# Differential attention heads ahead of the plain ones, their root on GpSimd, q/k squares as two fp32r parts, and the forget gate inside the first query group

### What is the reference?

```python
def fox_attention(h, w_in, b_f, q_gain, k_gain, w_o):       # 16 heads of 64
    q, k, v, f_logit = jnp.split(h @ w_in, [d_, 2 * d_, 3 * d_], axis=-1)
    q = rms_norm(q.reshape(b_, s_, 16, 64), q_gain) * 64 ** -0.5
    k = rms_norm(k.reshape(b_, s_, 16, 64), k_gain)
    cum_f = jnp.cumsum(jax.nn.log_sigmoid(f_logit + b_f), axis=1)
    s = q @ k.T + cum_f[q] - cum_f[k]                       # causal
    return softmax(s) @ v @ w_o

def hybrid_attention_mixer(x, ...):                         # 8 plain heads, 4 differential ones
    qa, ka, va, qb, kb, vb = jnp.split(x @ w_in, ATTN_SPLITS, axis=-1)
    # qa, ka, qb, kb: rms norm over each 64 columns
    oa = dilated_mixture_attention(qa, ka, va, slopes[:8])
    # differential: p = softmax of two 64-wide score maps, values of width 128
    ob = (p[:, :, 0] - lam * p[:, :, 1]) @ vb
    ob = rms_norm(ob, b_sub_norm) * (1.0 - lam_init)
    return jnp.concatenate([oa, ob], axis=-1) @ w_out
```

### Which lines change?

The forget gate's two ring units move between tiles 3 and 4 of the first query group and write the other PSUM buffer. The squares of q and k are split by ScalarE (`SH`) and VectorE (`SL`), and two fp32r matmuls sum them where one float32 matmul did; the four tiles' sums stand at two places in the next group instead of four. In the hybrid attention the differential pairs come first (`SECOND`); their root moves to GpSimd, in fourteen dependent steps, and each is turned in a PSUM bank within the loop two pairs later. The output projection takes its row blocks in the new order, and no turn is inserted in it.

```diff
+
+SECOND = (4, 5, 6, 7, 0, 1, 2, 3)
 COMBINED = 4
+
+FINISHED = {True: (1, 2, 3, 4, 5, 6, 7, 8), False: (1, 2, 3, 5, 4, 6, 7, 8)}
...
-            return fox or i < COMBINED
+            return fox or i >= COMBINED
+
+        def tile_of(fox, i):
+
+            return i if fox else SECOND[i]
 
         def before(pair, a, b):
 
-            n = PAIRS + COMBINED
-            return a * min(pair, n) + b * max(pair - n, 0)
+            n = min(max(pair - PAIRS, 0), COMBINED)
+            return a * (pair - n) + b * n
...
                                 diagonal = TB[slot][:, SEG[qt + 1] - 128:SEG[qt + 1]]
                                 ins = pl.tensor_tensor(diagonal, diagonal, maskf[:, :], ALU.add)
                             ins.then_inc(bias_masked, 1)
+                        if not st["fox"] and i >= COMBINED:
+                            k = i - COMBINED
+                            v, y, t = pst[:, 0, :], RS[:, k % 2, :], pst[:, 1, :]
+                            pl.wait_ge(sub_summed, 4 * k + 4)
+                            pool_link(pl.tensor_scalar(v, SZ[:, k % 2, :], 1.0 / 128, EPS, ALU.mult, ALU.add))
+                            pool_link(pl.tensor_scalar(y.bitcast(I32), v.bitcast(I32), -0.5, RSQRT_SEED, ALU.mult, ALU.add))
+                            for step in range(3):
+                                pool_link(pl.tensor_tensor(t, v, y, ALU.mult))
+                                pool_link(pl.tensor_tensor(t, t, y, ALU.mult))
+                                pool_link(pl.tensor_scalar(t, t, -0.5, 1.5, ALU.mult, ALU.add))
+                                ins = pl.tensor_tensor(y, t, y, ALU.mult)
+                                if step < 2:
+                                    pool_link(ins)
+                            ins.then_inc(sub_root, 1)
...
+                        F(SH[:, t, :], WK[:, t, :], ACT.Copy).then_inc(qk_hi, 1)
+
                     for i in range(4):
                         c_end = c + 4
+                        if st["fox"] and i == 0:
+                            split_until(c + 3 + RING)
+                            act.wait_ge(f_neg, 1)
+                            F(piece[0:HEADS, 512:1024], piece[0:HEADS, 0:512], ACT.Exp).then_inc(f_exp, 1)
+                            c_end = c + 5
                         split_until(c_end + RING)
                         act.wait_ge(chunk_used, c_end)
...
+                            if t:
+                                square_hi(4 * q + t - 1, t - 1)
+                        square_hi(4 * q + 3, 3)
...
+                        if st["fox"] and i == 0:
+                            split_until(c - 1 + RING - 1)
+                            dve.wait_ge(chunk_used, c - 1)
+                            z, e_, w = (piece[0:HEADS, 512 * k:512 * k + 512] for k in range(3))
+                            m, p, zz, mn = accf[0:HEADS, 5120:5632], SG[0:HEADS, 0, :], SG[0:HEADS, 1, :], PR[0:HEADS, 0, :]
+                            TS(mn, PS[(g + 1) % 2][0:HEADS, 0, :], P("bf")[0:HEADS, :], None, ALU.add).then_inc(f_read, 1)
+                            dve.wait_ge(f_read, 1)
+                            link(TS(w, mn, -1.0, None, ALU.mult))
+                            TT(z, w, mn, ALU.min).then_inc(f_neg, 1)
+                            link(TS(m, mn, 0.0, None, ALU.min))
+                            c += 1
+                            split_until(c - 2 + RING)
+                            dve.wait_ge(f_exp, 1)
+                            log1p_half(w, e_, zz, p)
...
+                            dve.wait_ge(qk_hi, 4 * q + t + 1)
+                            TT(SL[:, t, :], WK[:, t, :], SH[:, t, :].bitcast(F32), ALU.subtract).then_inc(qk_lo, 1)
                         for p in range(2):
...
@@ -1080,16 +1132,14 @@
                     split_until(c + 8 + RING)
                 elif kind == "attend":
                     p0, fox = st["a"] // 2, st["fox"]
-                    for i in range(PAIRS + (2 if fox else 3)):
+                    for i in range(PAIRS + 2):
                         if 1 <= i < PAIRS:
                             pair_scores(p0 + i, i, fox, g, (0, 1))
                         if 3 <= i and not plain(fox, i - 3):
                             b = p0 + i - 3
-                            ot, sums = OT[:, b % 2, :, :], SZ[:, b % 2, :]
-                            dve.wait_ge(sub_summed, 4 * (i - 3 - COMBINED + 1))
-                            link(TS(st4[:, 4, :], sums, 1.0 / 128, EPS, ALU.mult, ALU.add))
-                            rsqrt(st4[:, 3, :], st4[:, 4, :], st4[:, 5, :])
-                            TT(ot, ot, st4[:, 3, :].unsqueeze(2).broadcast_to((128, 4, 128)), ALU.mult)\
+                            ot = OT[:, b % 2, :, :]
+                            dve.wait_ge(sub_root, i - 3 + 1)
+                            TT(ot, ot, RS[:, b % 2, :].unsqueeze(2).broadcast_to((128, 4, 128)), ALU.mult)\
                                 .then_inc(sub_normed, 1)
                         if 1 <= i <= PAIRS:
                             pair_sums(p0 + i - 1, i - 1, fox)
...
+                            STT(HL[:, k, :], attend_bank(5, g), gains[:, 6:7], HH[:, k, :].bitcast(F32),
+                                ALU.mult, ALU.subtract).then_inc(o_ready, 1)
                         if 1 <= i <= PAIRS:
                             b = p0 + i - 1
                             if b >= 1:
...
                 else:
-                    pe.wait_ge(combined, 4 * (i - COMBINED + 1))
...
+                    if r == 1 and not fox and 3 <= i < 3 + COMBINED:
+                        pe.wait_ge(o_ready, KT - 1 + FINISHED[fox][i - 3])
                     if r == 2 and pair >= 1:
...
-            def turn_pair(st, k):
-
-                pe.wait_ge(sub_normed, k - COMBINED + 1)
-                pe.wait_ge(s_ready, 4 * st["a"] + 8 * PAIRS)
+            def turn_pair(pair, i, fox, g):
+
+                pe.wait_ge(sub_normed, i + 1)
+                if plain(fox, i + 2):
+                    pe.wait_ge(pt_vec, before(pair + 2, 3, 1) + 1)
+                else:
+                    pe.wait_ge(pt_act, before(pair + 2, 2, 2) + 2)
                 for qt in range(4):
-                    mm = nc.tensor.transpose(attend_bank(k - COMBINED, st["g"])[:, 128 * qt:128 * qt + 128],
-                                             OT[:, (st["a"] // 2 + k) % 2, qt, :], ident[:, :])
+                    mm = nc.tensor.transpose(attend_bank(5, g)[:, 128 * qt:128 * qt + 128],
+                                             OT[:, pair % 2, qt, :], ident[:, :])
...
+                    q = st["q"]
+
+                    def stat(gq, ts, idx):
 
                         def go():
-                            pe.wait_ge(qk_square, idx + 1)
-                            MM(PS[gq % 2][:, t, :], bones[:, :], WK[:, t, :], start=True, stop=True).then_inc(qk_stat, 1)
+                            for t in ts:
+                                pe.wait_ge(qk_lo, idx + t + 1)
+                                MM(PS[gq % 2][:, t, :], bonesr[:, :], SH[:, t, :], start=True, stop=False)
+                                MM(PS[gq % 2][:, t, :], bonesr[:, :], SL[:, t, :], start=False, stop=True).then_inc(qk_stat, 1)
...
+                    def forget(c=c, g=g):
+
+                        pe.wait_ge(bank_free, g)
+                        pe.wait_ge(h_ready, 8 * n)
+                        pe.wait_ge(lo_done, c + 3)
...
-                            r = c % RING
                             for i, (l, x) in enumerate(((wh[:, r, w], HH[:, k, :]), (wh[:, r, w], HL[:, k, :]),
                                                         (wl[:, r, w], HH[:, k, :]))):
-                                mm = MM(PS[g % 2][:, 0, :], l, x, start=(k == 0 and i == 0), stop=(k == KT - 1 and i == 2))
...
+
                     inserts = None
                     for i in range(6):
-                        ready = h_ready_at if i == 0 and not st["fox"] else None
+                        ready = h_ready_at if i == 0 else None
+                        with_forget = st["fox"] and i == 0
+                        if st["fox"] and i == 1:
+                            pe.wait_ge(f_read, 1)
                         if i < 4:
-                            group(c, g, KT, h_tile, ready, inserts)
-                            inserts = {2 + t: stat(g, t, 4 * (q + i) + t) for t in range(4)}
+                            group(c, g, KT, h_tile, ready, {3: forget} if with_forget else inserts,
+                                  skip_after=3 if with_forget else 99)
+                            inserts = {2: stat(g, (0, 1), 4 * (q + i)), 3: stat(g, (2, 3), 4 * (q + i))}
                         else:
                             if i == 5:
...
                             if k == KT - 1:
                                 return [(bank_free, ga + 1)]
-                            return [(o_ready, st["o"] - (KT - 1) + k + 1)]
+                            return [(o_ready, st["o"] - (KT - 1) + max(k + 1, KT - 2))]
...
```

(88 more changed lines are left out.)

46 lines of the change are left out of this document (19 added, 27 removed).

### What does the profiler show before the change?

One profiled execution on the slowest core, in us unless ns is written; L12 is line 12 of the kernel. 1 busy time (PEld: TensorE's weight loads), 2 busy tenths in 40 slices (PEclk: granted clock), 3 DMA queues, 4 the chain that ended last, 5 costly groups with the idle time before them and its releaser, 6 DMA issues. The chain is left out here.

```text
span 3098.6 us, 35854 instructions
## 1 busy us (share of the span) xinstructions
PE 3003.3 (97%) x13700; PEld 2433.7 (79%) x13700; DVE 1622.7 (52%) x2177; ACT 1111.1 (36%) x1476; POOL 140.7 (5%) x249
## 2 busy tenths in 40 slices
PE   6999989999999999999999999979999998999999
PEld 4888868888788887767888877667888877788887
DVE  7545566544563336675433355665535557655353
ACT  4322233322332223354432233454423337443241
POOL 0100001000010000031000000000000003000000
PEclk8999989999999999999999999999999999999999
DMA  7645516545363222242233222412232322232322
GB/s 278 226 157 181 186 48 204 196 143 165 106 214 105 95 95 93 82 156 83 88 96 101 95 88 68 145 58 94 95 102 88 102 89 75 75 102 98 100 91 72
DMA packets 100224, 366.81 MB, mean 118 GB/s; under 512 B 11088, under 2 KB 11520, under 8 KB 100112
## 3 DMA queue, kind: packets, MB, share of 16 engines
q1 hardware_dynamic: 76944, 277.08, 27.0%
q0 software_dynamic: 23168, 88.17, 8.5%
HBM read 363.03 MB, written 2.18 MB: 118 GB/s over the span
## 5 line engine op out<-in xcount | busy, mean ns | idle before, releaser
L724 DVE TENSOR_TENSOR wl<-raw,wh 128x1024 fp32r<-128x1024 f32 x501 | 612.3, 1230 | 1059.2 <-ACT wh L413 1057.6
L1247 PE MATMUL PS<-HH,wh 128*128 128x512 f32 x2488 | 983.1, 395 | 16.0 <-issue 5.6
L1247 PE MATMUL PS<-HH,wl 128*128 128x512 f32 x2488 | 971.5, 390 | 0.0
L1247 PE MATMUL PS<-HL,wh 128*128 128x512 f32 x2488 | 971.4, 390 | 0.0
L413 ACT ACTIVATE wh<-raw 128x1024 fp32r<-128x1024 f32 x501 | 523.6, 1055 | 1240.8 <-PE PS L1247 1183.3
L1247 PEld LDWEIGHTS PS<-HH,wh 128*128 128x128 f32 x2488 | 469.3, 189 | 121.7 <-issue 11.7
L1247 PEld LDWEIGHTS PS<-HL,wh 128*128 128x128 f32 x2488 | 469.4, 189 | 102.2 <-issue 5.7
L1247 PEld LDWEIGHTS PS<-HH,wl 128*128 128x128 f32 x2488 | 469.1, 189 | 98.4
L1247 PE MATMUL PS<-AH,wh 128*128 128x512 f32 x848 | 330.1, 389 | 4.5 <-DVEq L1173 3.2
L1247 PE MATMUL PS<-AH,wl 128*128 128x512 f32 x848 | 329.9, 389 | 0.0
L1247 PE MATMUL PS<-AL,wh 128*128 128x512 f32 x848 | 329.9, 389 | 0.0
(11 more groups left out here) (233 smaller groups left out, 2741.6 us busy)
## 6 DMA issues: line engine op xcount, KB each, us to landing
raw<-in_stream SPq DMA_DIRECT2D x501, 512.0 KB, 3.4
acc<-in_stream POOLq DMA_DIRECT2D x86, 512.0 KB, 4.7
piece<-in_stream POOLq DMA_DIRECT2D x42, 512.0 KB, 4.6
arena<-in_stream SPq DMA_DIRECT2D x16, 512.0 KB, 11.7
TBa<-negcum POOLq DMA_DIRECT2D x8, 640.0 KB, 5.2
TBa<-in_alibi POOLq DMA_DIRECT2D x8, 640.0 KB, 4.8
TBb<-negcum POOLq DMA_DIRECT2D x4, 640.0 KB, 4.4
piece<-negcum POOLq DMA_DIRECT2D x4, 640.0 KB, 5.6
```

What stands on the lines that cost most here:

```text
L724: TT(wl[:, r, :], raw[:, r, :], wh[:, r, :].bitcast(F32), ALU.subtract).then_inc(lo_done, 1)
L1247: mm = MM(PS[g % 2][:, j, :], l, x, start=(first and i == 0), stop=(last and i == 2))
```

### How fast was the old version?

| what | value |
|---|---|
| time, median of 3 | 3099.94 us (3099.0 to 3100.62) |
| profiled execution, its own time | 3100.42 us |
| span of the profile | 3098.6 us |
| PE busy | 3003.3 us, 97% |
| DVE busy | 1622.7 us, 52% |
| ACT busy | 1111.1 us, 36% |
| POOL busy | 140.7 us, 5% |
| mean granted TensorE clock | 0.987 of full speed |
| 2042.0 to 2075.2 us (last differential pairs): PE busy, granted clock | 19.52 us, 0.85 |
| 2035 to 2060 us: granted clock | 0.80 |

### What was predicted before the run?

TensorE, busy 97% of the span, was taken to bound the kernel. Gains of 13.9 (squares), 4.9 (gate) and 7 us (differential heads) made 26 us off 3099.9, so 3074 us, range 3063 to 3084.

### Faster or slower?

About level: a run takes 0.46% less time than it did.

The changed kernel takes 3085.74 us (median of 5, 3081.3 to 3085.96) against 3099.0 us (median of 5, 3097.46 to 3100.62): 13.3 us less, ratio 0.9954 with a 95% interval of 0.994 to 0.9969. The kernel became faster, by half of what was forecast, and the time lies outside the range of 3063 to 3084.

What follows compares the result with a forecast made beforehand.

Steps and rivals of the forecast that it cites:

- The squares: Query and key groups of both attentions: fp32r matmuls save 0.43 us on each of 32 sums, 13.9 us in all.
- The forget gate: Its 24 matmuls, placed behind four units of the query group, take 5.5 us instead of 10.3: 4.9 us less.
- The differential heads: Hybrid attention, differential pairs ahead of plain ones: 7 us gained, of 16 that this part could give.
- the empty tail: End of the hybrid attention's pair loop: plain pairs fill it, removing its two waits of some 5 us.
- the root: Differential heads: GpSimd's fourteen steps cost up to 6 us where VectorE took 2.2; VectorE may stand for it.
- the read of the turned tile: Hybrid attention's loop: this read now stands in the way of TensorE's transposes; no size given.
- The clock: Hybrid attention: granted at 0.80 to 0.85 during TensorE's waits before, it holds once plain pairs fill the tail.
- The way to slower: GpSimd's steps and bank waits cost 6 us in each of eight pairs, late sums 1 us per group: 3106 us; slower 0.02.
- The new bank waits: Pairs of the attention: together with GpSimd's steps they cost 6 us in each of eight pairs, in the slower case.
- the late sums: Groups of squares: they stall TensorE 1 us in each group in the slower case; otherwise expected ready in time.

### Why was the prediction half right: the projections gave 19 us and the new order of the pairs took 7 back?

The forecast was 3074 us, a gain of 26; measured were 3085.74 us, a gain of 13.3. The main cause of the difference is that putting the differential heads first, forecast to gain 7 us, cost about 7.

**The squares: right, in size too.** The argument was that a float32 sum of 512 columns holds TensorE 0.89 us and two fp32r matmuls 0.46, with VectorE and ScalarE keeping up. The hybrid projection, which holds sixteen sums and no gate, went from 134.17 to 127.24 us, 0.433 us a sum, and TensorE was busy for all but 0.5 us of it. For 32 sums that is 13.9 us, as forecast.

**The forget gate: right.** The step was that its 24 matmuls, which waited for the normed tiles, would run without a wait behind four weight units of the query group. They went from 10.3 to 5.44 us. The projection of the forgetting attention gave 12.2 us; less 6.9 for its squares, 5.3 belong to the gate and to the start of the group, where 4.9 were forecast.

**The differential heads: wrong, and in sign.** The step was that the differential pairs, put first, no longer leave an empty tail, as plain pairs fill it: of four waits of TensorE for a combined map (the difference of the two softmax maps of a pair), two of about 1.7 us would stay, two of about 5 us and the one for the last norm (2.4 us) would go, and the clock would hold, worth 7 us in all. With the new projections and the attention left as before, the kernel took 3077.9 us, and with the new attention 3085.7: the new attention costs 7.9 us. By the stretch from its first scores to the next norm's broadcast it costs 7.2 us (149.6 to 156.8), one profiled execution of each. This is the main cause of the outcome: 20.8 us less with the projections alone (19.2 by their own stretches), and 7.9 us of them lost in the new attention. Of the 7.2 us, 3.3 are idle time of TensorE and 3.9 are the same 754 matmuls taking longer (133.75 instead of 129.86 us).

The step that failed first is the empty tail. The four waits for combined maps are still there, in the changed kernel 2.8, 1.3, 4.9 and 1.5 us, 10.4 in all where 13.2 stood before and some 3.4 were forecast. With the last norm's wait gone, 5.2 us were saved, and new waits of 5.9 us, for the turned tile to be read, took that back. Three things were misjudged in that step.

First, the waits before a combined map do not come from a lack of other work on TensorE. In order of time each iteration is a chain: TensorE makes scores of the next pair, VectorE adds the bias to them, norms an earlier pair and combines the maps of the present one, and TensorE then transposes them. One iteration of the changed kernel, in order of time on the two engines:

```profile
2004.13 3.79 PE L1381 MATMUL PS<-arena 64*128 64x128 f32 x12
...
2006.38 0.29 DVE L927 CUSTOM_DVE_ANT_0 acc<-PS,TBb 128x128 f32<-128x128 f32 x1 [3.09 <-PE PS L1381]
...
2010.47 1.94 DVE L945 SCALAR_TENSOR_TENSOR acc<-acc,rz 128x512 f32<-128x512 f32 x4
...
2012.47 0.66 PE L1429 MATMUL PS<-ident,acc 128*128 128x128 f32 x4 [1.46 <-DVE acc L945]
```

The plain pairs come behind these iterations, not into them. With the root cut to two steps in both orders (its three Newton steps left out) the new order still took 4.3 us more (150.6 against 146.4 us), all of it idle time of TensorE. In it the plain pairs that follow carry the turning of the differential tiles: two such iterations took 9.66 and 9.67 us, where a plain one of the old order takes 8.07, with a wait of 0.93 and 0.94 us in them for the turned tile's read. TensorE's first transposes of two iterations, with the root cut, in the new order and then in the old one:

```profile
2022.53 0.66 PE L1421 MATMUL PS<-ident,acc 128*128 128x128 f32 x4
2024.12 1.97 PE L1421 MATMUL PS<-ident,acc 128*128 128x128 f32 x16 [0.93 <-DVE HL L1156]
...
2032.19 0.66 PE L1421 MATMUL PS<-ident,acc 128*128 128x128 f32 x4
```

```profile
1988.80 2.40 PE L1401 MATMUL PS<-ident,acc 128*128 128x128 f32 x20
...
1996.87 2.40 PE L1401 MATMUL PS<-ident,acc 128*128 128x128 f32 x20
```

Together the two are 3.2 us longer than two plain ones of the old order, out of 4.3 us in all. That the order's cost lies there is a reading of the traces: no run took the turning out of them.

Second, the root. It cost 3.2 us in the old order on VectorE (149.6 against 146.4 us with it cut), 10.9 us in the new order on VectorE (161.6 against 150.6), and 6.2 us on GpSimd (156.8 against 150.6). So GpSimd is the better place for it in this order, by 4.8 us. Taken in this way the 7.2 us are 4.3 for the order without the root and 6.2 less 3.2 for the root, which is a division of the same stretches and no further proof. GpSimd's fourteen steps take 3.85 us from first to last, less than the 6 us that the forecast allowed, and VectorE stood 4.6 us for them, in two places: once before a combination and once before a plain pair's sums. The prediction said that VectorE might stand, and gave it no term of its own. With the steps cut on GpSimd, TensorE's idle time fell by 3.2 us and its busy time by 3.0. In the old order the root stood before a combination twice as well, so its place ahead of one does not tell the two orders apart; in the new one the other two roots stand before plain pairs and the reads of turned tiles, where in the old one the loop was at its end.

Third, the read of the turned tile (a differential head's output, transposed for the output projection). TensorE waited 5.9 us for it, in four places, which the prediction named and left without a price. Using that bank later removed 5.2 us of the wait but 2.2 us of the stretch (3.7 us by the medians), and with the root cut it removed nothing (150.6 to 151.2 us). In the second case TensorE's idle time did fall, by 2.8 us, and its matmuls took 3.4 us more at a lower mean clock (0.91 against 0.94). How much of the wait is a cost of its own therefore stays open. Part of it is the root: in the worst of the four, VectorE had stood 1.95 us for the root, did the norm and its sums and bias, and read the tile 2.0 us after that stand. In order of time, the changed kernel's VectorE and then its TensorE:

```profile
2034.08 0.69 DVE L1142 TENSOR_TENSOR acc<-acc,RS 128x512 f32<-128x512 f32 x1 [1.95 <-POOL RS L423]
...
2036.04 0.74 DVE L1164 SCALAR_TENSOR_TENSOR HL<-PS,gains,HH 128x512 fp32r<-128x512 f32 x1
```

```profile
2036.84 1.97 PE L1429 MATMUL PS<-ident,acc 128*128 128x128 f32 x16 [2.31 <-DVE HL L1164]
```

**The clock: wrong.** It was to hold. Over the loop of the pairs the mean granted clock fell instead. Kernel before, then the changed one:

```profile
1995.26:2075.22 79.96, 64.40 (x452) 45.60 (x452) 60.73 (x211) 49.53 (x163) 5.23 (x10) 0.88 0.29 102
```

```profile
1972.17:2059.03 86.86, 68.54 (x457) 45.47 (x457) 57.27 (x180) 51.40 (x172) 16.61 (x66) 0.85 0.26 95
```

TensorE was busy 4.1 us more for the same matmuls. Its long waits now stand in the early iterations, with score matmuls behind them: after the wait of 4.9 us twelve of them took 3.79 us instead of 2.00, at a granted clock of 0.50, its lower level of 1.2 GHz. The Trainium skill, "TensorE: Matmul & The Clock Gate", section "Terms", prices such time at its length times the share of pulses withheld. An estimate by that, from means of 0.88 over 80.0 us and 0.85 over 86.9 us, is 9.6 and 13.0 us, 3.4 more, and the trace's 4.1 us agrees roughly. With the root cut, TensorE was busy as long in the new order as in the old (130.75 and 130.86 us, at 0.94 and 0.93), so the clock is no part of the order's own 4.3 us. It is part of what the root costs in the new order. No run held the clock up, and the old attention varied by 1.0 us in busy time (129.86 us whole, 130.86 with its root cut), so the share is rough.

**The way to slower.** The forecast gave it 2%, at 3106 us, with 6 us lost in each of eight pairs and 1 us in each of eight groups. From 3074 us that sum is 3130; 3106 comes out with the four differential pairs. The new bank waits did come, 5.9 us in all, and the root cost 6.2 us; the late sums hardly did, as TensorE stood idle for 0.5 us in the whole hybrid projection.

### What carries over to other kernels?

Before moving a stage so that it overlaps with others, find the chain that sets its iteration: where TensorE's waits come from a dependency that passes through VectorE and back, neighbours in other iterations do not fill them, and may inherit some. A small serial piece on the way (here a root of eleven or fourteen tiny steps) is priced by what stands behind it in each iteration, and not by its own length; the same root on the same engine cost 3.2 us in one order and 10.9 in the other. Work taken from an engine that never waits, such as a float32 matmul turned into two fp32r ones, paid its full length here. Time the parts of a bundled change stage by stage, since a good one hid a bad one here. And where a wait is removed, look at busy time as well as at idle time: with the later bank the matmuls took back part of what the waits gave, and once all of it.

### What did the runs show of the hardware?

- A float32 matmul of 512 columns with 128 rows held TensorE 0.89 us (two of them start 3.62 us apart with twelve matmuls of 0.2275 us between), and two fp32r ones 0.46 us.
- A step of 128 x 4 elements took 0.20 us on GpSimd and started 0.28 us after the one it depended on; on VectorE 0.16 us and 0.20 us. 128 columns took GpSimd 452 ns; by these two, an estimate, some 0.19 us of a small step are fixed. The Trainium skill, "GPSIMD Engine Reference", section "2.1 Instruction dispatch", has each core pop an instruction and call its routine in software, at some tens of cycles an instruction. The trace agrees in that there is a fixed part, and does not show its origin.
- A stretch in which TensorE hardly waits repeated almost exactly: the new hybrid projection took 127.20 to 127.24 us in seven kernels. A stretch with waits did not: the old attention took 150.4 and 149.6 us, with the lower clock on other matmuls each time (behind the first wait of 1.89 us, twelve score matmuls took 3.05 us in one and 3.66 us in the other).
